# Two sums of squares in one piece, fewer settling products, and the lower weight halves 128 bytes farther on

**Profiler page.** The page is one execution under the profiler, slowest core; times in us unless marked ns, Lnnn a source line. Parts: engine busy times, 40 slices in busy tenths (PEclk is TensorE's granted clock), DMA queues, the critical chain, the costliest instruction groups (busy, mean ns, idle before and its releaser), DMA issues.

```text
span 1299.3 us, 29241 instructions
## 1 busy us (share of the span) xinstructions
PE 1271.3 (98%) x12180; PEld 1238.1 (95%) x12180; DVE 918.1 (71%) x1314; ACT 757.4 (58%) x980; POOL 40.0 (3%) x34
## 2 busy tenths in 40 slices
PE   9999999999999999999999999999999999999997
PEld 8999999998899999998988999999998889999997
DVE  4789886488479886488656477665587779666557
ACT  6667665367667665368544266554465876554444
POOL 1010000010010000000000010000010001000000
PEclk9999999999999999999999999999999999999999
DMA  8455555555345555545302036555534335555520
GB/s 339 167 223 195 194 194 194 194 195 197 129 162 195 194 194 197 194 163 185 131 34 85 18 138 227 194 194 205 194 132 152 130 127 201 210 194 194 194 98 33
DMA packets 31980, 220.61 MB, mean 170 GB/s; under 512 B 3712, under 2 KB 3840, under 8 KB 6160
## 3 DMA queue, kind: packets, MB, share of 16 engines
q1 hardware_dynamic: 30672, 213.36, 45.2%
q0 software_dynamic: 784, 4.85, 1.0%
q10 hardware_dynamic: 432, 1.05, 0.2%
HBM read 218.20 MB, written 1.05 MB: 169 GB/s over the span
## 4 chain that ended last, share of the span: by engine, by line
PE 83%; DVE 10%; ACT 5%; issue 1%; DMA 1%; POOL 0%; SPq 0%; DVEq 0%; ACTq 0%; POOLq 0%
PE ps L1901 21%; PE ps L1903 20%; PE ps L1902 20%; PE ps L1912 16%; DVE w_lo L1119 3%; ACT w_hi L507 2%; PE ps L1907 2%; PE ps L1909 2%; PE ps L1908 2%; DVE xt L1171 1%; PE ps L2143 1%; DVE xA L1182 1%; DMA raw<-stream 1%; ACT L525 0%; DVE xB L1182 0%
## 5 line engine op out<-in xcount | busy, mean ns | idle before, releaser
L1119 DVE TENSOR_TENSOR w_lo<-raw,w_hi 128x2048 fp32r<-128x2048 f32 x197 | 449.9, 2288 | 141.0 <-ACT w_hi L507 140.8
L507 ACT ACTIVATE w_hi<-raw 128x2048 fp32r<-128x2048 f32 x197 | 376.6, 1915 | 160.2 <-PE ps L1903 155.9
L1901 PE MATMUL ps<-xB,w_hi 128*128 128x256 f32 x1120 | 311.9, 278 | 0.0
L1902 PE MATMUL ps<-xB,w_hi 128*128 128x256 f32 x1120 | 309.8, 277 | 0.0
L1903 PE MATMUL ps<-xB,w_lo 128*128 128x256 f32 x1120 | 309.8, 277 | 0.0
L1901 PE MATMUL ps<-xA,w_hi 128*128 128x256 f32 x744 | 210.0, 282 | 2.0 <-DVE gl L1526 1.6
L1901 PEld LDWEIGHTS ps<-xB,w_hi 128*128 128x128 f32 x1120 | 210.6, 188 | 1.3 <-issue 0.9
L1902 PEld LDWEIGHTS ps<-xB,w_hi 128*128 128x128 f32 x1120 | 210.3, 188 | 0.1
L1903 PEld LDWEIGHTS ps<-xB,w_lo 128*128 128x128 f32 x1120 | 210.3, 188 | 0.0
L1903 PE MATMUL ps<-xA,w_lo 128*128 128x256 f32 x744 | 206.4, 277 | 0.0
L1902 PE MATMUL ps<-xA,w_hi 128*128 128x256 f32 x744 | 206.4, 277 | 0.0
(11 more groups left out here) (316 smaller groups left out, 1856.5 us busy)
## 6 DMA issues: line engine op xcount, KB each, us to landing
raw<-stream SPq DMA_DIRECT2D x199, 1024.0 KB, 4.8
raw<-stream SPq DMA_DIRECT2D x4, 512.0 KB, 7.8
at_bias<-rel POOLq DMA_DIRECT2D x1, 2048.0 KB, 8.1
hT<-x_t SPq DMA_DIRECT2D x4, 256.0 KB, 6.8
lora_w<-lora POOLq DMA_DIRECT2D x1, 1024.0 KB, 5.5
out_t<-xt SPq DMA_DIRECT2D x4, 256.0 KB, 2.6
hcon<-hyc POOLq DMA_DIRECT2D x1, 576.0 KB, 3.9
wsT<-wst ACTq DMA_DIRECT2D x1, 512.0 KB, 4.4
```

Of the source, the lines that this page charges most:

```text
L507: nc.scalar.activation(w_hi[c.slot][:], raw[c.slot][:], ACT.Copy).then_inc(hi_made, 1)
L1119: nc.vector.tensor_tensor(w_lo[c.slot][:], raw[c.slot][:], w_hi[c.slot][:].bitcast(F32), ALU.subtract).then_inc(lo_made, 1)
L1901: nc.tensor.matmul(out, wh, xh, start=start, stop=False, skip_group_check=True)
L1902: nc.tensor.matmul(out, wh, xl, start=False, stop=False, skip_group_check=True)
```

**Timings so far.**

- median of three runs: 1300.93 us (1300.87 to 1302.28)
- the profiled execution, its own time: 1301.2 us
- its span: 1299.3 us
- granted TensorE clock over the span: 0.998
- TensorE busy: 98% of the span, 12180 products
- VectorE busy: 71%
- ScalarE busy: 58%
- chain that ended last: PE 83%, DVE 10%, ACT 5%

**Task.**

```python
def rmsnorm_2(x, g):
    xf = x.astype(F32)
    y = xf * lax.rsqrt(jnp.mean(xf * xf, axis=-1, keepdims=True) + NORM_EPS)
    return (y * g.astype(F32)).astype(x.dtype)

def conv_glu(hn, w_in, conv_w, conv_b, w_out):
    u, gate_in = jnp.split(hn @ w_in, 2, axis=-1)
    c = (conv_w[0] * shift_right(gate_in, 2) + conv_w[1] * shift_right(gate_in, 1)
         + conv_w[2] * gate_in + conv_b)
    return (jax.nn.gelu(c, approximate=False) * u) @ w_out

def second_block(...):
    h = x
    for i in range(DEPTH):
        hn = rmsnorm_2(h, attn_norm[i])
        mix = sb_rwkv_mixer(hn, ...) if i % 2 == 0 else mla_mixer(hn, ...)
        h = h + mix
        h = h + conv_glu(rmsnorm_2(h, ffn_norm[i]), ...)
        e = rmsnorm_2(p[i] @ ple_w_proj[i], ple_norm[i])
        gate = jax.nn.sigmoid(rmsnorm_2(h, ple_gate_norm[i]) @ ple_w_gate[i])
        h = h + gate * e
    return rmsnorm_2(h, final_norm)
```

**Patch.** The sum ahead of the MLA stage is no longer apart: both of its products now stand at k step 5 rather than at 4 and 5. The 64-column product ahead of the sum of `N_FF2` goes. In the late feed-forward stages (f of 2 and 3) the settling product ahead of the gate chunk of pair 2 goes. In both gated-embedding stages the two sums of `pl_sq` stand together at k step 3 of chunk 1 rather than at 3 and 4, and a settling product is put ahead of chunk 2. A pad of 32 columns (128 bytes on each partition) is declared ahead of `w_lo`, and the pad ahead of x is cut from 40 columns to 8: `w_lo`, `hT`, `vec`, `eye_ones` and `rs` lie 128 bytes farther on, all from `xB` on stays.

```diff
-SUM_APART = (N_FF0, N_AT, N_FF1, N_ML, N_FF3)
+SUM_APART = (N_FF0, N_AT, N_FF1, N_FF3)
...
         w_hi = [sb(f"w_hi{i}", [P, CHUNK], F32R) for i in range(RING)]
+        sb("lo_offset", [P, 32])
         w_lo = [sb(f"w_lo{i}", [P, CHUNK], F32R) for i in range(RING)]
...
-        sb("x_offset", [P, 40])
+        sb("x_offset", [P, 8])
...
             def sum_first(n):
 
                 pe.wait_ge(sq_folded, FOLD_AT[n] + 1)
-                if n == N_FF2:
-                    plain(half(4, 0)[:, 0:64], ones, ones[:, 0:64])
                 plain(half(4, 0), ones, xt[:, 6, :], True, False)
...
-                def pair(q, par, cu, cg, ready=None, settled=(False, False)):
+                def pair(q, par, cu, cg, ready=None, settled=False):
                     if ready is None:
                         pe.wait_ge(up_used, q + (base - 1))
-                    if settled[0]:
+                    if settled:
                         settle(2 * par)
                     wide_chunk(cu, 2 * par, x, ready)
                     if ready is None:
                         pe.wait_ge(gate_conv, q + (base - 1))
-                    if settled[1]:
-                        settle(2 * par + 1)
                     wide_chunk(cg, 2 * par + 1, x)
...
-                pair(2, 0, Chunk(c0 + 4), Chunk(c0 + 5), None, (True, f >= 2))
+                pair(2, 0, Chunk(c0 + 4), Chunk(c0 + 5), None, True)
...
-                def e_first():
+                def e_sums():
                     pe.wait_ge(e_folded, i + 1)
                     plain(half(5, 1), ones, pl_sq[:, 4, :], True, False)
-
-                def e_second():
                     plain(half(5, 1), ones, pl_sq[:, 5, :], False, True).then_inc(e_ss, 1)
...
-                    early = {3: e_first, 4: e_second} if g == 1 else {}
+                    early = {3: e_sums} if g == 1 else {}
+                    if g == 2:
+                        settle(GATE_BANK[g])
                     wide_chunk(Chunk(C0[f"pl_g{i}"] + g), GATE_BANK[g], xA, x_ready(o) if g == 0 else None, early)
```

**Effect.** The edit hardly moved the run time (-0.29%).

| | before | after |
|---|---|---|
| median, eight runs each | 1301.08 us | 1296.60 us |
| ratio of the times | | 0.9971 (95%: 0.9959 to 0.9984) |
| span of the profiled execution | 1299.3 us | 1295.3 us |

The kernel became 0.29% faster, 3.8 us; the interval runs from 2.1 to 5.3 us. The forecast was 1297.6 us.

What follows compares the result with a forecast made beforehand. TensorE, busy for 98% of the span, was taken to bound the kernel. Gains of 2.2 (MLA sums), 0.4 (merged sums), 0.2 (small products) and 0.5 (last stage) made 3.3 us, hence 1297.6 us, range 1291 to 1305.

Steps and rivals of the forecast that it cites:

- The 64-column product: Ahead of the sum of `N_FF2`: taking this product out was to save about 0.2 us.
- The sums ahead of MLA: Ahead of the MLA projection: twelve products fill TensorE's 1.86 us wait and the clock may not fall; 2.2 us taken.
- The move of the lower weight halves: Lower weight halves moved by 128 bytes: no price; products with them could change pace either way, widening the range.
- The last stage: Last gated-embedding stage: the new settling product may quicken 96 products from about 0.124 to 0.113 us; 0.5 us taken.
- Merged sums of the embedding stages: Both gated-embedding stages: merging the sums saves one switch to plain fp32 in each, about 0.2 us each.
- The settling products taken out: Late feed-forward stages: two settling products go, about 0.2 us each; two put in elsewhere cost 0.2 us each.
- The way to a slower kernel: Feed-forward stage: without the second settling product, or with new addresses, 1392 products stay slower; 9 us lost, 1306.9 us; slower 0.20.

**Why the prediction was right in its sum, and where its terms were off.**

**The outcome.** The kernel became 3.8 us faster (ratio 0.9971). The main cause is the place of the first sum of squares ahead of the MLA projection: this edit alone gave 2.0 us (ratio 0.9985, 0.9974 to 0.9996), and undoing it in the changed kernel took 2.5 us back at the middle (0.9990, 0.9974 to 1.0006, in place of 0.9971, 0.9959 to 0.9984); in both traces it is worth 3.0 us. A second cause is likely but not shown by time: in the profiles with the tensors moved, products no longer fall to the slower of two paces for long, but moving the tensors alone gave a middle of 1.0 us with an interval that includes none (0.9992, 0.9981 to 1.0003). What is left, 0.8 us at the middle, is less than the intervals can tell; the small edits were not timed by themselves, and the trace has the first gated-embedding stage 0.7 us shorter and each settling product that went at 0.25 us.

That the sum of 3.3 us lies so near the measured 3.8 is in part luck: the term of the moved tensors stood at nothing, the merged sums and the largest term came out larger in the trace than taken, and a half-clock spell of 1.6 us in the profile, which was not forecast, stands against them.

**The sums ahead of MLA** were the forecast's largest term: twelve products should fill TensorE's wait for the folded squares, and the clock might then not fall; 2.2 us taken, 1.4 to 2.8 given as its bounds. The mechanism held: the wait shrank from 1.86 to 0.47 us, the granted clock in that stretch rose from 0.58 to 1.00, and the products behind moved by 3.0 us, in the edit alone as in its undoing, a little over the upper bound; in time the edit alone gave 2.0 us (0.5 to 3.4). It has two halves. The twelve products in the idle time are one; the half-clock spell that no longer follows the idle time is the other. Keeping TensorE busy in the wait with useless products, and nothing else, already gave the second: the twelve products between the sums took 1.6 us rather than 2.8, the stream behind moved by 1.8 of the 3.0 us, which leaves 1.2 us for the first half, and the time ratio was 0.9984 (0.9967 to 1.0001). The Trainium skill, page "TensorE: Matmul & The Clock Gate", section "What's actually happening", says that a gate passes half or all of a 2.4 GHz clock according to how busy the engine has lately been; the traces agree with the two levels, as products there start 213 ns apart in the spell and 113 ns apart outside it.

**What scatters the times.** At 983 to 988 us the spell fell in all four profiles that have the wait of 1.85 to 1.87 us there (the kernel before, both kernels with the sums apart and tensors moved, and the changed kernel with the sums apart again), and in none of the four without it. Elsewhere spells come in some executions only: TensorE waits 2.4 to 2.5 us near 65 us in all eight profiles and 2.4 us near 592 us too, and a spell followed the first in five and the second in two of them; others fell near 702 us and at 785 to 790 us, also behind waits. Of 58 executions of the kernel before, 14 had a mean granted clock of 0.998 and took 1300.2 us on average, 6 had 0.994 and took 1304.9 us. In the changed kernel's profile one fell at 785 us and took 1.6 us.

**The move of the lower weight halves** had no price in the forecast's sum; it only widened the range. This is the term that was missed. The pace in the trace of before is 117.8 ns in stretches that begin, nearly all of them, behind plain fp32 products or stalls and last until another such break. Behind 50 us, 872 weight products of it stand in unbroken stretches of 29 or more at that pace. At 4.5 ns each that is an estimate of 3.9 us of TensorE's time, of which waits for VectorE can take back a part. In the three profiles at the new addresses (the changed kernel, the same with the sums apart again, the moved tensors alone) there is no such stretch; in the other three at the old ones they hold 503 to 864 products. So the slow stretches go with the old addresses, but the addresses don't fix them: from 72 to 88 us the kernel before was slow, the changed kernel was quick, and so were two kernels with the addresses and, up to there, the instructions of the kernel before (all the edits without the moved tensors, and TensorE kept busy in the wait). The 0.8 us that went from 68 to 88 us can't be put down to the addresses alone. What decides the pace in one execution stays open. The Trainium skill, page "TensorE: Matmul & The Clock Gate", section "Back-to-back issue gap", gives the distance of two isolated warm products as columns over 2.4 GHz plus 2.5 ns, which is an estimate of 109.2 ns for 256 columns; both measured paces, 113.3 and 117.8 ns, lie above it.

**The last stage** was given 96 products at 0.124 us that a settling product could bring down to 0.113, 0.5 us taken. The 0.124 was misread: it came from a window of 8 us with 67 records (8.28 us over 67), and that window also held the slower plain products of the final norm. The products ahead of them ran at 117.8 ns. The difference was 4.5 ns, so 0.4 us for 96 products, and from 1268 to 1288 us the changed kernel gained 0.4 us in all. Nor was that shown to be the settling product's doing: all six other kernels, four of them with the old instructions there, gained 0.3 to 0.4 us on the kernel before in the same stretch, as its profile alone is slow from 1274 to 1287 us.

**Merged sums of the embedding stages** were priced as one switch saved, 0.2 us each. In the first such stage the gain was 0.7 us, in the changed kernel and again with the old addresses (the difference to before falls from 6.02 to 5.31 us). Two things were mis-sized. In TensorE's stream the merge saved 0.45 us, not 0.2, and the new settling product cost 0.3 of it again. And the path was another one: ScalarE's root waits for the second sum, VectorE for the root, and with both sums in one piece the second no longer waits behind a k step of weight products. VectorE was idle 0.38 us ahead of its scaling rather than 1.07, so its chain ended sooner against TensorE's stream, and TensorE's wait of 0.63 us for x at 975 us is gone. In the last stage the two edits together brought nothing that the kernels without them don't show too.

**The settling products taken out** were forecast at 0.2 us each and measured 0.25 us each. The 64-column product, at 0.2 us, gave 0.2 us at 766 us, but TensorE waits for the convolution at 784 us and waited longer there, so that nothing was left (the changed kernel is 0.67 us ahead of the kernel before at 764 us and 0.64 us at 784 us). The way to a slower kernel, feed-forward stages left at the slower pace without them, did not come: behind the settling product that stays both late stages ran at 113.3 ns, even at the old addresses. But with every edit at the old addresses single runs spread from 1295.1 to 1306.6 us, more than its one profile explains, so whether such a stage is sometimes caught in the slow pace stays open.

**Also open:** which distance between tensors matters. With the lower halves left in place and only the tensors behind them moved, some slow stretches became quick and others slow, and the kernel was slower (1.0018, 1.0004 to 1.0031); in its profile it gained 0.6 us of pace from 72 to 96 us and lost 1.9 from 276 to 408, the rest of its longer span is spells at half clock. Slow stretches of more than 100 products between 272 and 400 us stand in its profile alone, which is the clearest sign that addresses matter. Moving x along with the lower halves was not tried.

**What to carry to other kernels.**

Ahead of a wait of TensorE look for products that need nothing of what it waits for: they pay twice, for the idle time and for the half-clock spell that may follow it (1.2 and 1.8 us here). Read the pace from the distance of starts in a clean stretch rather than from a count in a window that may hold other work. When tensors are moved in SBUF, even by 128 bytes, compare the pace stretch by stretch, but in more than one profile of each kernel, as a stretch with the same instructions and addresses ran at either pace here. Judge a gain of some tenths of a per cent by many executions, as one spell (1.4 to 1.7 us) weighs nearly half as much as the change.

**What the runs showed of the hardware.**

- TensorE with 256-column fp32r products has two steady paces at full granted clock: 113.3 and 117.8 ns, marked by durations of 276 and 281 ns. It mostly stays in one until a plain product or a stall; near 1268 us of the kernel before it changed behind a single product that started 129 ns after the one ahead.
- Stretches of 29 or more products at the slower pace (behind 50 us) hold 503 to 872 products in the four profiles at the old addresses, 952 with only the tensors behind the lower halves moved, and none in the three at the new ones. Which stretches are slow differs between profiles with the same instructions and addresses.
- A settling product of 32 columns in a stream of 256-column products took 0.25 us, and standing two plain sums of 256 columns together rather than apart saved 0.4 to 0.45 us of the stream.
- A half-clock spell came behind the 1.85 to 1.87 us wait at 983 to 988 us in four profiles of four, and behind the wait for the convolution at 784 to 790 us in three of the five where it was 1.92 to 2.00 us long; where it was 1.43 to 1.45 us, in none of three. Behind waits of 2.4 to 2.5 us near 65 us one came in five of eight, so the length of the wait alone does not decide it.
